# Keys and values of a cross-attention memory: fp32 products replaced by three products of rounded parts

**Profiler page.** One profiled execution on the slowest core, in us unless ns is written; L12 is line 12 of the kernel. 1 busy time (PEld: TensorE's weight loads), 2 busy tenths in 40 slices (PEclk: granted clock), 3 DMA queues, 4 the chain that ended last, 5 costly groups with the idle time before them and its releaser, 6 DMA issues.

```text
span 673.9 us, 11079 instructions; the slowest of 8 cores (670.8 to 673.9 us)
## 1 busy us (share of the span) xinstructions
PE 633.1 (94%) x4627; PEld 579.9 (86%) x4627; DVE 295.2 (44%) x810; ACT 160.7 (24%) x341; POOL 95.8 (14%) x171
## 2 busy tenths in 40 slices
PE   4999999999999999999998999999999689999993
PEld 3899888899999799978897898899978689999882
DVE  4797962778755644034433452000220334334112
ACT  4627223212122200235443340002122020000101
POOL 2300000000243644302222220000001000000001
PEclk9999999999999989999998999999999979999997
DMA  7512111010122103699976648994556938998000
GB/s 236 185 55 73 64 63 62 1 63 1 63 86 73 44 25 127 176 321 307 347 263 227 207 147 241 328 340 157 193 179 174 325 124 264 300 300 264 1 1 31
DMA packets 19606, 108.51 MB, mean 161 GB/s; under 512 B 3346, under 2 KB 4914, under 8 KB 8420
## 3 DMA queue, kind: packets, MB, share of 16 engines
q1 hardware_dynamic: 15408, 97.01, 43.0%
q0 software_dynamic: 3568, 10.73, 5.7%
q10 hardware_dynamic: 580, 0.06, 0.1%
HBM read 107.23 MB, written 0.56 MB: 160 GB/s over the span
## 4 chain that ended last, share of the span: by engine, by line
PE 89%; DVE 6%; ACT 1%; DMA 1%; issue 1%; POOL 1%; POOLq 0%; SPq 0%; DVEq 0%
PE PS L456 30%; PE PS L516 15%; PE PS L524 11%; PE PS L1459 8%; PE PS L1023 6%; PE PS L483 3%; PE PS L714 2%; PE PS L700 2%; PE PS L555 2%; PE PS L585 1%; PE PS L596 1%; PE PS L475 1%; DVE SB L826 1%; PE PS L762 1%; PE PS L499 1%; PE PS L932 1%
## 5 line engine op out<-in xcount | busy, mean ns | idle before, releaser
L456 PE MATMUL PS<-XF,RAW 128*128 128x130 f32 x832 | 96.2, 279 | 6.0 <-DVE XF L916 6.0
L456 PEld LDWEIGHTS PS<-XF,RAW 128*128 128x128 f32 x832 | 95.9, 195 | 6.2 <-issue 6.1
L516 PE MATMUL PS<-WH,XH 128*128 128x256 f32 x288 | 85.2, 296 | 0.0
L516 PE MATMUL PS<-WL,XH 128*128 128x256 f32 x288 | 81.5, 283 | 0.0
L516 PE MATMUL PS<-WH,XL 128*128 128x256 f32 x288 | 81.4, 283 | 0.0
L456 PE MATMUL PS<-XRES,RAW 128*128 128x130 f32 x512 | 61.3, 279 | 0.0
L456 PEld LDWEIGHTS PS<-XRES,RAW 128*128 128x128 f32 x512 | 59.7, 194 | 1.2 <-issue 1.0
L516 PEld LDWEIGHTS PS<-WH,XH 128*128 128x128 f32 x288 | 54.9, 191 | 2.8 <-ACT VC L537 0.6
L516 PEld LDWEIGHTS PS<-WL,XH 128*128 128x128 f32 x288 | 55.1, 191 | 0.0
L516 PEld LDWEIGHTS PS<-WH,XL 128*128 128x128 f32 x288 | 54.9, 191 | 0.0
L524 PE MATMUL PS<-XH,WH 128*128 128x512 f32 (+1 forms) x128 | 47.0, 367 | 0.0
(11 more groups left out here) (343 smaller groups left out, 1046.4 us busy)
## 6 DMA issues: line engine op xcount, KB each, us to landing
RAW<-in_w_slots SPq DMA_DIRECT2D x87, 1024.0 KB, 6.4
XRAW<-in_xT SPq DMA_DIRECT2D x8, 513.0 KB, 8.1
MB<-cum_scratch POOLq DMA_DIRECT2D x8, 512.0 KB, 16.4
MB<-in_rel POOLq DMA_DIRECT2D x8, 320.0 KB, 5.4
RAW<-in_w_slots SPq DMA_DIRECT2D x8, 128.0 KB, 10.5
MRAW<-in_memT POOLq DMA_DIRECT2D x1, 1024.0 KB, 15.6
XRES<-in_x_own POOLq DMA_DIRECT2D x1, 520.0 KB, 4.7
GROW<-in_g_row POOLq DMA_DIRECT2D x1, 512.0 KB, 7.9
```

The source lines that it names most:

```text
L456: mm = pe.matmul(dst[:, f, :], w[:, c0:c0 + P], x[:, k, :], start=(k == 0), stop=(k == nk - 1))
L516: mm = pe.matmul(dst[:, 0:256], x_[:, k, p0:p0 + P], w_(q)[:, w], start=(k == 0 and x_ is xh and w_ is wh), stop=(k == KD - 1 and x_ is xl ...
```

**Timings so far.**

| | before |
|---|---|
| time, median of 3 | 675.29 us (675.27 to 676.17) |
| the profiled execution | 675.83 us, span 673.9 us on the slowest core |
| granted TensorE clock, mean | 0.984 |
| TensorE busy | 633.1 us (94%) |
| VectorE busy | 295.2 us (44%) |
| ScalarE busy | 160.7 us (24%) |
| chain that ended last | PE 89%, DVE 6%, ACT 1% |
| from 412 to 441 us (the keys) | PE 28.44 of 29.00 us, DVE 0.85, ACT 2.26, DMA share 0.99 |
| emptying one cao pair on VectorE | 0.42 + 0.43 us, one pair every 1.8 us |

**Computes.**

```python
def _memory_cross_attention(x, mem, wq, wkv, wo):
    q = (x @ wq).reshape(Bsz, S, XA_HEADS, XA_HEAD_DIM)
    k, v = jnp.split(mem @ wkv, 2, axis=-1)      # mem (256 x 1024), wkv (1024 x 2048)
    ...
    o = jnp.einsum('bhqk,bkhd->bqhd', p.astype(v.dtype), v)
    return o.reshape(Bsz, S, D_MODEL) @ wo
```

**Change tried.** The memory (MRAW) is split once, during the attention, into a rounded part MH and a remainder ML. Each of the eight weight slots is split too: ScalarE copies it, rounded, to one of two buffers WKH, and VectorE subtracts that from the slot and writes the remainder WKL into the slot's own place. A pair is then 48 products of rounded parts in place of 16 in fp32. The first two slots are split while TensorE has the cao pairs; each later one when the pair two places before it is done.

```diff
+        def act_mem_split(act):
+            act.wait_ge(mem_loaded, 16)
+            act.wait_ge(pv, HEADS)
+            for h in range(2):
+                c = slice(h * 4 * MEM, (h + 1) * 4 * MEM)
+                act.activation(MH[:, c], MRAW[:, c], ACT.Copy).then_inc(mem_hi, 1)
...
+        def act_kv_split(act, i):
+            n = MEM_SLOT[MEM_PAIRS[i]]
+            act.wait_ge(raw[HOME[n]], 16 * loads_before(n))
+            if i >= 2:
+                act.wait_ge(pair_done, MEM_PAIRS[i - 2] + 1)
+            else:
+                act.wait_ge(pv, 2 * HEADS)
+            for h in range(2):
+                c = slice(h * PC, (h + 1) * PC)
+                act.activation(WKH[i % 2][:, c], RAWS[HOME[n]][:, c], ACT.Copy).then_inc(wk_hi, 1)
+        def dve_kv_split(dve, i):
+            n = MEM_SLOT[MEM_PAIRS[i]]
+            for h in range(2):
+                c = slice(h * PC, (h + 1) * PC)
+                dve.wait_ge(wk_hi, 2 * i + h + 1)
+                dve.tensor_tensor(WKL[HOME[n]][:, c], RAWS[HOME[n]][:, c], WKH[i % 2][:, c].bitcast(F32),
+                                  ALU.subtract).then_inc(wk_lo, 1)
...
 # ScalarE
+                if step == MEM_SPLIT_STEP:
+                    act_mem_split(act)
-            for m in STAGE_PAIRS["cao"] + STAGE_PAIRS["km"] + STAGE_PAIRS["wo"]:
+            act_kv_split(act, 0)
+            act_kv_split(act, 1)
+            for i, m in enumerate(STAGE_PAIRS["km"]):
                 after_pair(m)
+                act_kv_split(act, i + 2)
             for j, m in enumerate(STAGE_PAIRS["vm"]):
                 after_pair(m)
                 if j == 0:
+                    act_kv_split(act, 6)
                     act_ln_begin(act, 0, rt, sq, OWN)
...
+            act_kv_split(act, 7)
...
 # TensorE, memory_pair(m)
-                wait_loaded(pe, m)
...
+                        if f == 0 and k % 4 == 0:
+                            pe.wait_ge(wk_lo, 2 * i + k // 4 + 1)
+                        ks = slice(k * 256, (k + 1) * 256)
+                        for t, (w, x) in enumerate(((whi, mh), (whi, ml), (wlo, mh))):
+                            a, b = ((w[:, ks][:, fs], x[:, k, :]) if PAIR_LIST[m][0] == "km"
+                                    else (x[:, k, fs], w[:, ks]))
+                            mm = pe.matmul(dst[:, f, :], a, b, start=(k == 0 and t == 0), stop=(k == KD - 1 and t == 2))
...
 # VectorE
+                if step == MEM_SPLIT_STEP:
+                    dve_mem_split(dve)
             for m in STAGE_PAIRS["cao"]:
                 after_pair(m)
-            for m in STAGE_PAIRS["km"] + STAGE_PAIRS["wo"]:
+                if m - PAIR0["cao"] in (0, 2):
+                    dve_kv_split(dve, (m - PAIR0["cao"]) // 2)
+            for i in range(2, 6):
+                dve_kv_split(dve, i)
+            for m in STAGE_PAIRS["wo"]:
                 after_pair(m)
             for j, m in enumerate(STAGE_PAIRS["vm"]):
                 after_pair(m)
                 if j == 0:
                     dve_ln_begin(dve, 0, rt, OWN)
+                    dve_kv_split(dve, 6)
...
+            dve_kv_split(dve, 7)
```

More of the change, by code:

```diff
@@ L130 @@
                for m in range(len(PAIR_LIST))]
+RAW_KB = (64.5, 72.5, 80.5, 96.5, 88.5, 104.5, 0, 8, 175.75, 189, 133.5, 141.5, 197, 16)
+MEM_PAIRS = STAGE_PAIRS["km"] + STAGE_PAIRS["vm"] + STAGE_PAIRS["vl"]
+MEM_SLOT = {m: PAIR_PIECE[m][0] // 2 for m in MEM_PAIRS}
+MEM_SPLIT_STEP = PAIRS + 1
 ACT_EMPTIES = ("fq", "cq", "gs", "gate", "km", "vm", "vl", "xq")
@@ L288, in hybrid_layer @@
         P4, HH = at("P4", 203.375, 4 * OWN), at("HH", 205.4375, 4 * OWN)
-        RAWS = [at(f"RAW{b}", kb, 2048) for b, kb in enumerate(
-            (64.5, 72.5, 80.5, 96.5, 88.5, 104.5, 0, 8, 175.75, 189, 133.5, 141.5, 197, 16))]
+        RAWS = [at(f"RAW{b}", kb, 2048) for b, kb in enumerate(RAW_KB)]
         SB = at("SB", 16, 2 * S)
@@ L309, in hybrid_layer @@
         MRAW = at("MRAW", 197, KD * MEM)
+        MH, ML = at("MH", 116.75, KD * MEM, F32R), at("ML", 197, KD * MEM, F32R)
+        WKH = [at("WKH0", 149.5, 2048, F32R), at("WKH1", 32, 2048, F32R)]
         KM, VM = at("KM", 157.5, KD * MEM), at("VM", 16, 2 * D)
@@ L322, in hybrid_layer @@
         STATS = at("STATS", 56.25, 4 * 6 + 8)
+        WKL = {HOME[n]: at(f"WKL{n}", RAW_KB[HOME[n]], 2048, F32R) for n in MEM_SLOT.values()}
         PS = ctx.enter_context(nc.psum_tensor("PS", [P, 8 * HALF], F32))
@@ L389, in hybrid_layer @@
         merged, mem_loaded = sem("merged"), sem("mem_loaded")
+        mem_hi, mem_lo, wk_hi, wk_lo = sem("mem_hi"), sem("mem_lo"), sem("kv_weights_hi"), sem("kv_weights_lo")
         dv = sem("dve_chain")
@@ L437, in wait_loaded, with dve_mem_split @@
                 pe.wait_ge(raw[HOME[n]], 16 * loads_before(n))
+        def act_mem_split(act):
[4 more added lines that the diff above has]
+                act.activation(MH[:, c], MRAW[:, c], ACT.Copy).then_inc(mem_hi, 1)
+        def dve_mem_split(dve):
+            for h in range(2):
+                c = slice(h * 4 * MEM, (h + 1) * 4 * MEM)
+                dve.wait_ge(mem_hi, h + 1)
+                dve.tensor_tensor(ML[:, c], MRAW[:, c], MH[:, c].bitcast(F32), ALU.subtract).then_inc(mem_lo, 1)
+        def act_kv_split(act, i):
[10 more added lines that the diff above has]
+            n = MEM_SLOT[MEM_PAIRS[i]]
+            for h in range(2):
+                c = slice(h * PC, (h + 1) * PC)
+                dve.wait_ge(wk_hi, 2 * i + h + 1)
+                dve.tensor_tensor(WKL[HOME[n]][:, c], RAWS[HOME[n]][:, c], WKH[i % 2][:, c].bitcast(F32),
+                                  ALU.subtract).then_inc(wk_lo, 1)
         def wait_pair(eng, m):
@@ L1445, in _ @@
                 filler(m)
-            mraw = v3(MRAW, KD, MEM)
+            mh, ml = v3(MH, KD, MEM), v3(ML, KD, MEM)
             def memory_pair(m):
                 dst = pair_out(m, 256)
+                i = MEM_PAIRS.index(m)
+                whi, wlo = WKH[i % 2], WKL[HOME[MEM_SLOT[m]]]
                 wait_banks(pe, m)
-                wait_loaded(pe, m)
                 for f in range(2):
+                    fs = slice(f * P, (f + 1) * P)
                     for k in range(KD):
[L1456 to L1459, removed]
+                        if f == 0 and k % 4 == 0:
[5 more added lines that the diff above has]
+                            mm = pe.matmul(dst[:, f, :], a, b, start=(k == 0 and t == 0), stop=(k == KD - 1 and t == 2))
                 mm.then_inc(pair_done, 1)
-            pe.wait_ge(mem_loaded, 16)
+            pe.wait_ge(mem_lo, 2)
             for m in STAGE_PAIRS["km"]:
```

**After the run.** The edit saved 1.0% of the run time.

The changed kernel takes 668.74 us (median of 4 runs, 667.46 to 669.73) against 675.33 us (675.27 to 676.17): a ratio of 0.990, with a 95% interval of 0.9885 to 0.9916, so 5.7 to 7.8 us less. The profiled execution took 667.46 us, span 665.6 us, mean granted clock 0.984.

What follows compares the result with a forecast made beforehand. TensorE was taken to bound the kernel where the change acts: -9.1 us on its pairs plus 2 us for a later bank gave -7 us, a little less for small waits, so 668.9 us, range 665.8 to 672.6.

Steps and rivals of the forecast that it cites:

- a gain of 9.1 us on TensorE: Eight key and value pairs: 55.5 us in fp32 becomes 8 x 5.8 us with rounded products, giving back 9.1 us.
- one new wait: Before the first key pair: VectorE's first two splits delay emptying the last chunk-output pair's bank by about 2 us.
- small waits: Places not named: they make the gain a little less than the summed 7 us.
- The splits hide: Steady run of pairs: VectorE needs 2.7 us per 5.8 us pair, ScalarE works one pair ahead, so splits add nothing.
- The memory's own split: In the step where TensorE has a projection pair and scores before needing either engine: nothing counted.
- The layer norm: Behind the second value pair: it just fits under a third pair that is 1.1 us shorter.
- The way to slower: New waits before the key pairs bring all eight to 7.39 us, 59.1 us together; kernel 681 us; chance of slower 0.05.

**Why the prediction was right.**

The prediction was 668.9 us: a gain of 9.1 us on TensorE, less 2 us for one new wait and some 0.7 us for small waits that it did not name. The kernel takes 668.74 us. The mechanism was right; that the total came within 0.2 us is partly luck. The chain of waits shows 9.24 us gained, 1.64 us lost in the wait and 0.23 us lost at the queries, 7.4 us in all, where the prediction's terms come to 6.4 us; the difference of the medians, 6.6 us, lies between.

**The products are on the path, and three rounded ones are shorter than one in fp32.** This is the main cause of the gain. Sixteen fp32 products of a pair took 6.91 us on a TensorE that never waited between them; the 48 rounded ones take 5.75 us, where 5.7 to 6.0 us were read from the same triples in the kernel's projections. Over the eight pairs 27.86 + 4 x 6.91 = 55.5 us became 23.26 + 4 x 5.75 = 46.3 us, 9.24 us less. With the products changed alone, and almost no splitting, the span fell 9.9 us; with two products per term in place of three it fell 20.1 us, at the same 0.120 us each.

**The gain is smaller than the count of passes says.** An fp32 product took 27.86 us / 64 = 0.435 us here, a rounded one of the same 256 columns 5.75 us / 48 = 0.120 us, so three rounded products cost 17% less than one in fp32. Taking the pace from the kernel's own triples is what made the sum right. The Trainium skill, "FP8 and Floating Point Precision", section "TensorE Precision Notes", states that true fp32 is four passes through the array. The Trainium skill, "TensorE: Matmul & The Clock Gate", section "Back-to-back issue gap", lists 262 cycles at 2.4 GHz, 0.109 us, as the isolated gap for 256 columns. The trace agrees with the two taken together, 0.435 us being four times 0.109, and a rounded product does not keep that gap in this kernel. An estimate from those two pages of the Trainium skill, three passes for four, would have been 55.5 / 4 = 13.9 us in place of 9.24.

**The splits hide, as said.** A slot costs ScalarE 2 x 1.046 us and VectorE 2 x 1.221 us beside 5.75 us of TensorE, a pair ahead. The prediction had taken 1.37 us for a subtraction at worst, the mean of four in one stretch of the projections; the median of all 18 in the projections is 1.219. The Trainium skill, "VectorE: DVE Perf Modes", section "The TRN2 errata", has (N + 151) / 0.96 ns for an fp32 add of two tensors, 1.224 us at N = 1024; the subtraction here agrees at 1.221. The memory's own split, for which nothing was counted, cost nothing that the chain shows: the stretch of attention around it took 25.0 us (358.20 to 383.21) where it took 25.1 before (359.08 to 384.20). With all splits running and the products left in fp32, the kernel was 1.9 us slower in span, 1.64 us of it in one wait.

**The one large cost is the bank, and it was named.** About 2 us were put down for the last chunk-output pair, emptied late because VectorE splits weights between those pairs; the wait ahead of the first key pair grew by 1.64 us, from 0.56 to 2.20. With the second split moved behind the emptying of that pair the wait was 0.56 us again and the span 663.0 us in the mean, 9.7 us under before where the changed kernel was 7.1 us under.

**The layer norm all but fits.** The prediction said that it just fits under a value pair that is 1.1 us shorter. The queries behind it took 0.23 us more, also with the products changed alone: VectorE's half of the norm's result came 0.12 us ahead of the queries' first weight load, which had stood idle for 0.16 us, where it had been 0.9 us ahead before. With two products in place of three, and so a pair of 3.83 us, the norm stuck out by 1.9 us.

**The way to slower is real, but small, and the profiled execution was spared it.** The prediction held that the new waits could bring all eight pairs to 7.39 us for 48 products, a pace seen in the projections, and the kernel to 681 us. That row was slow by its clock. TensorE had stood idle for 1.65 us ahead of it, and the granted clock, still 1.00 when it took up work again, was 0.50, the lower of its two levels (1.2 GHz), from 236.6 to 239.6 us. On three of the eight cores of the same execution the same 48 products took 5.85 us after the same idling. In the changed kernel's profiled execution the new wait of 2.2 us left the granted clock at 1.00 on every core, and all pairs ran at 0.120 us a product. It need not have: with all splits, the same wait and the products left in fp32, the clock fell to 0.50 behind it on one core of six, and the key pairs took 29.55 us in place of 27.86; with two products in place of three it fell on one core of eight, 17.09 us in place of 15.59. Each fall cost 1.5 to 1.7 us once, behind the wait; the slow pace over all eight pairs, 59.1 us in place of 46.3, would have cost 12.8. What decides whether the clock falls is not shown: idling of 1.65 us was followed by a fall on five cores of eight, the wait of 2.2 us on two of 22.

The end-to-end gain, 6.6 us with an interval of 5.7 to 7.8, holds the 7.4 us of the chain. The two profiled executions differ by 8.3 us in span (673.9 and 665.6), of which 0.9 us was there before the change acts, so the chain accounts for that difference; over all runs the mean spans differ by 7.1 us, and why the medians differ by a little less is not settled.

**What to carry to other kernels.**

Where TensorE sets the path, price three rounded products by the pace that such products have in the same kernel, not by counting passes: here 0.120 us against 0.109 us for a pass of fp32, so 1.16 us of 6.91 is what a pair gives back. When a helper engine gets new work, look for what it empties: 2.4 us of splitting ahead of one bank was the one large cost, and one place later in the same queue the wait was what it had been before. Before a slow row is taken as a price, read the granted clock of its stretch, and the same row on the other cores. A new wait on TensorE can cost more than its own length: here up to 1.7 us more on some cores, and nothing on others.

**What was not expected of the hardware.**

A rounded product against 256 columns took 0.120 us back to back, 10% more than one pass of an fp32 product of the same shape (0.109 us), with one recorded weight load each of about 0.19 us behind the products; it did not depend on whether the stationary side was the weights (23.26 us / 192 = 0.121) or the memory (5.75 us / 48 = 0.120). What sets the 0.011 us is open. Reading the slots on ScalarE and VectorE while the weight loads moved 327 GB/s (DMA share 1.00, 411 to 437 us) lengthened neither: the subtraction took 1.22 us and the copy 1.05 us, as in the projections of the kernel before, where the DMA share was 0.14 to 0.15 from 60 to 140 us (18 of each up to 330 us: a median of 1.219 us and a mean of 1.049). TensorE's clock does not follow from the wait alone: after the same wait it fell to 0.50 on some cores and stayed at 1.00 on others, at three places (ahead of the key pairs, ahead of the queries, and in the projections).
